# Three slots for the weight blocks of two passes, and another schedule for the gathers of the picked experts

## What was changed

There are three parts. First, from block 18 on, weight blocks go into three slots: the third, `u_third`, lies in the room of the hidden activations `hid`, which shrink in the two passes to what each pass needs. The load of block g+3 is issued where that of block g+2 was; it waits for the split of block g. Second, an activation column is gathered 56 sets ahead of its row instead of 32, so that the 24 more are fetched in the first blocks of the second pass (three per block, as before). Third, the blocks of the second pass from 198 on take 2.75 rows each instead of 2.5, so that 231 sets instead of 214 are done when the pass ends, and 281 instead of 298 are left for the output stage.

```diff
-ROW_LAG = 4
+LEAD = 56
...
-    return early + late * 5 // 2
+    return early + late * 11 // 4
...
+    cursor[0] = at_hid
+    hid_o = sb("hid_o", [128, 2, SP_T])
+    cursor[0] = at_hid
+    hid_f = sb("hid_f", [128, 2, TD])
+    u_third = sb("u_third", [128, D])
...
+    def u_slot(g):
+        return g % 2 if g < OWN0 else (g - OWN0) % 3
+    def u_of(g):
+        return u_third[:, :] if u_slot(g) == 2 else ur[:, u_slot(g), :]
+    def u_loads(g):
+        return sum(1 for j in range(g + 1) if u_slot(j) == u_slot(g))
+    def hid_of(g):
+        return hid[:, g % 2, :] if g < OWN0 else hid_o[:, g % 2, :] if g < DENSE0 else hid_f[:, g % 2, :]
...
     def split_high(e, g):
-        e.wait_ge(sem(f"u_in_{g % 2}"), (g // 2 + 1) * 16)
+        e.wait_ge(sem(f"u_in_{u_slot(g)}"), u_loads(g) * 16)
         need(e, "hidden", first(g - 1) if g >= 2 else 0)
-        nc.scalar.activation(uh[:, g % 2, :], ur[:, g % 2, :], ACT.Copy).then_inc(sem("u_hi"), 1)
+        nc.scalar.activation(uh[:, g % 2, :], u_of(g), ACT.Copy).then_inc(sem("u_hi"), 1)
...
+                    if g == DENSE0:
+                        e.wait_ge(sem(f"hid_out_{(g - 1) % 2}"), PK // 2 * 16)
...
                 for i in range(3 * (g - OWN_READY), 3 * (g - OWN_READY) + 3):
-                    if i < ACTS:
+                    if i < LEAD:
                         act_fetched(e, i)
...
         row_fetched(e, i)
-        if i + ACTS < PICKY * HK:
-            act_fetched(e, i + ACTS)
+        if i + LEAD < PICKY * HK:
+            act_fetched(e, i + LEAD)
...
             def block_in(g):
-                if g >= 2:
-                    sp.wait_ge(sem("u_lo"), g - 1)
+                if g == OWN0 + 2:
+                    sp.wait_ge(sem("keys_mm"), 3 * NQB)
+                elif g >= 2:
+                    sp.wait_ge(sem("u_lo"), g - 2 if g > OWN0 + 2 else g - 1)
...
             for g in range(NB):
-                if g + 2 < NB:
+                if g < OWN0:
                     block_in(g + 2)
+                if g == OWN0:
+                    block_in(g + 2)
+                if OWN0 <= g and g + 3 < NB:
+                    block_in(g + 3)
```

More of the change, by code:

```diff
@@ L256, in hymba_step_kernel @@
     hid = sb("hid", [128, 2, T])
+    cursor[0] = at_hid
[3 more added lines that the diff above has]
+    u_third = sb("u_third", [128, D])
+    assert at_hid + 2 * T * 4 >= cursor[0]
+    cursor[0] = at_hid + 2 * T * 4
     at_sel = cursor[0]
@@ L1440, in h_act @@
                     split_high(e, g + 2)
-                nc.scalar.activation(hid[:, g % 2, o:o + w], ps[:, h_bank(g, k), 0:w],
+                at = o - (SP_T if g >= DENSE0 else 0)
+                nc.scalar.activation(hid_of(g)[:, at:at + w], ps[:, h_bank(g, k), 0:w],
                                      ACT.Copy if g < NQB else ACT.Gelu_apprx_tanh).then_inc(sem("gelu"), 1)
@@ L1469, in split_low @@
         e.wait_ge(sem("u_hi"), g + 1)
-        nc.gpsimd.tensor_tensor(ul[:, g % 2, :], ur[:, g % 2, :], uh[:, g % 2, :].bitcast(F32), ALU.subtract).then_inc(sem("u_lo"), 1)
+        nc.gpsimd.tensor_tensor(ul[:, g % 2, :], u_of(g), uh[:, g % 2, :].bitcast(F32), ALU.subtract).then_inc(sem("u_lo"), 1)
     def dense_split_low(e, g):
@@ L1474, in dense_split_low @@
         e.wait_ge(sem("u_lo"), g)
-        nc.vector.tensor_tensor(ul[:, g % 2, :], ur[:, g % 2, :], uh[:, g % 2, :].bitcast(F32), ALU.subtract).then_inc(sem("u_lo"), 1)
+        nc.vector.tensor_tensor(ul[:, g % 2, :], u_of(g), uh[:, g % 2, :].bitcast(F32), ALU.subtract).then_inc(sem("u_lo"), 1)
     def operand_low(e, n):
@@ L1987, in block_in @@
             def block_in(g):
-                if g >= 2:
-                    sp.wait_ge(sem("u_lo"), g - 1)
+                if g == OWN0 + 2:
+                    sp.wait_ge(sem("keys_mm"), 3 * NQB)
+                elif g >= 2:
+                    sp.wait_ge(sem("u_lo"), g - 2 if g > OWN0 + 2 else g - 1)
                 if g < NQB:
-                    load(ur[:, g % 2, :].rearrange("p (c k) -> p c k", c=DC), wq[:, :, g * 128:(g + 1) * 128], f"u_in_{g % 2}")
+                    load(u_of(g).rearrange("p (c k) -> p c k", c=DC), wq[:, :, g * 128:(g + 1) * 128], f"u_in_{u_slot(g)}")
                 else:
-                    load(ur[:, g % 2, :], u_t[:, (g - NQB) % PK, :], f"u_in_{g % 2}")
+                    load(u_of(g), u_t[:, (g - NQB) % PK, :], f"u_in_{u_slot(g)}")
             for i, t in enumerate(ORD):
@@ L2039, in _ @@
                     if g < DENSE0:
-                        load(own_hidden(g - OWN0), hid[:, g % 2, 0:SP_T], f"hid_out_{g % 2}")
+                        load(own_hidden(g - OWN0), hid_of(g), f"hid_out_{g % 2}")
                     else:
-                        load(hid_d[g - DENSE0], hid[:, g % 2, SP_T:T], f"hid_out_{g % 2}")
+                        load(hid_d[g - DENSE0], hid_of(g), f"hid_out_{g % 2}")
                 if g == DENSE0 + 2:
```

## The computation

```python
def one_block(xt):                       # 128 tokens, D = 1024
    q = (xt @ w_q).reshape(128, 8, 2, 128)
    s = jnp.einsum('thpc,hpnc->thpn', q, keys)
    s1, i1 = lax.top_k(s[:, :, 0], 16)
    s2, i2 = lax.top_k(s[:, :, 1], 16)
...
    sc, pos = lax.top_k(cand, 16)
    eidx = jnp.take_along_axis(cidx, pos, axis=-1)
    gate = jax.nn.softmax(sc, axis=-1)
    act = jax.nn.gelu(jnp.einsum('thkd,td->thk', e_u[eidx], xt))
    w = gate * act
    return jnp.einsum('thk,thkd->td', w, e_v[eidx])
```

## The kernel as it stood

| | |
|---|---|
| Time, median of three runs | 3797.48 us (3795.67 to 3809.28) |
| Profiled execution: time, span | 3817.44 us, 3814.7 us |
| TensorE matmuls, busy | 3467.9 us, 91% of the span |
| VectorE, busy | 2333.4 us, 61% |
| GpSimd, busy | 1889.2 us, 50% |
| ScalarE, busy | 1125.3 us, 29% |
| HBM over the span | 188 GB/s |

### Profiler output for the unedited kernel

How to read it: one execution, slowest core, us unless ns; L and a number is a source line. 1 busy time by engine, 2 the same in 40 slices (tenths; PEclk the granted TensorE clock), 3 DMA queues, 4 the chain that set the end, 5 groups by cost and what they waited for, 6 DMA issues and landing times. The chain is left out here.

```text
span 3814.7 us, 48962 instructions
## 1 busy us (share of the span) xinstructions
PE 3467.9 (91%) x18442; PEld 2882.4 (76%) x18442; DVE 2333.4 (61%) x4168; ACT 1125.3 (29%) x2180; POOL 1889.2 (50%) x1430
## 2 busy tenths in 40 slices
PE   7999999999999999999999988888888888888888
PEld 5666567799877777778899987888877676776676
DVE  3333223411699787477788645655567777877786
ACT  2222212211232323366666522222222222222222
POOL 0000001011344444476776556777758888888861
PEclk9999999999999999999999999999999999999999
DMA  5000130111233334356687888888888888899894
GB/s 212 0 0 0 65 144 31 42 43 38 92 127 133 128 129 133 127 157 181 186 237 236 240 271 277 272 274 269 272 284 304 306 304 300 309 316 311 300 350 157
DMA packets 396628, 720.88 MB, mean 189 GB/s; under 512 B 188192, under 2 KB 206120, under 8 KB 395368
## 3 DMA queue, kind: packets, MB, share of 16 engines
q1 hardware_dynamic: 158696, 411.44, 31.2%
q0 software_dynamic: 90112, 268.76, 21.2%
q10 hardware_dynamic: 147600, 37.75, 4.3%
HBM read 598.47 MB, written 120.34 MB: 188 GB/s over the span
## 5 line engine op out<-in xcount | busy, mean ns | idle before, releaser
L1323 PE MATMUL ps<-xdh,uh 128*128 128x288 f32 x2304 | 696.4, 302 | 91.8 <-issue 91.0
L1714 POOL DMA_INDIRECT own_act<-hidden_of_own_tokens,where x512 | 636.7, 1244 | 154.6 <-issue 153.5
L1323 PE MATMUL ps<-xdl,uh 128*128 128x288 f32 x2304 | 690.7, 300 | 0.0
L1323 PE MATMUL ps<-xdh,ul 128*128 128x288 f32 x2304 | 690.2, 300 | 0.0
L1470 POOL TENSOR_TENSOR ul<-ur,uh 128x1024 fp32r<-128x1024 f32 x144 | 364.2, 2529 | 566.2 <-ACT uh L1381 566.2
L1381 ACT ACTIVATE uh<-ur 128x1024 fp32r<-128x1024 f32 x272 | 287.9, 1059 | 1085.6 <-DMA ur<-u_t 678.1
L1323 PEld LDWEIGHTS ps<-xdh,uh 128*128 128x128 f32 x2304 | 444.9, 193 | 105.3 <-issue 103.8
L1323 PE MATMUL ps<-xoh,uh 128*128 128x512 f32 x1152 | 459.4, 399 | 41.5 <-issue 40.5
L1323 PE MATMUL ps<-xol,uh 128*128 128x512 f32 x1152 | 451.7, 392 | 0.0
L1323 PE MATMUL ps<-xoh,ul 128*128 128x512 f32 x1152 | 451.0, 392 | 0.0
L1323 PEld LDWEIGHTS ps<-xdl,uh 128*128 128x128 f32 x2304 | 444.7, 193 | 0.6
(11 more groups left out here) (270 smaller groups left out, 5911.4 us busy)
## 6 DMA issues: line engine op xcount, KB each, us to landing
ur<-u_t SPq DMA_DIRECT2D x256, 512.0 KB, 4.1
vr<-v_w SPq DMA_DIRECT2D x128, 512.0 KB, 5.4
gates<-gs ACTq DMA_DIRECT2D x9, 4096.0 KB, 28.4
hidden_after_gelu<-hid SPq DMA_DIRECT2D x128, 288.0 KB, 3.7
act_in<-hidden_after_gelu SPq DMA_DIRECT2D x128, 288.0 KB, 5.8
gate_in<-gates SPq DMA_DIRECT2D x128, 288.0 KB, 6.7
hidden_of_own_tokens<-hid SPq DMA_DIRECT2D x128, 256.0 KB, 2.2
ur<-wq SPq DMA_DIRECT2D x16, 512.0 KB, 4.2
```

Of the source, the lines that this page charges most:

```text
L1323: i = nc.tensor.matmul(ps[:, h_bank(g, k), 0:w], lhsT, rhs, start=(m == 0), stop=(m == len(parts) - 1))
L1714: e.indirect_dma_start(own_act[:, t, c:c + 1], None, hid_own, bass.IndirectOffsetOnAxis(ap=where[:, t, 1, c:c + 1], axis=0), element_offse ...
```

## Measured

The edit saved 4.2% of the run time.

With the change the kernel takes 3638.45 us (median of three runs, 3638.43 to 3644.27), against 3797.48 us: a ratio of 0.9578, with a 95% interval of 0.9545 to 0.9611. The profiled execution took 3638.43 us, with a span of 3636.3 us. The profiled execution before (3817.44 us) was slower than its own median, so that the spans differ by more (178.4 us) than the medians do (159 us).

The account below looks back on a forecast made before the run. Each stage had another bound: TensorE nearly full with a load ring in the first pass, ring and GpSimd in the second, GpSimd in the output stage. 35 + 30 + 65 = 130 us, so 3668 us, range 3605 to 3740.

Parts of the forecast that it names:

- The ring of load and splits: First pass: a load issued one block earlier leaves the cycle of waits, gaining 35 us of TensorE's 41.5 us idle time.
- GpSimd's turn in the second pass: Second pass: at 2.75 rows GpSimd needs 7.9 us a block, so 34 more gathers fill most idle time freed.
- The prediction's way to a slower kernel: Second pass: GpSimd at 8.7 us a block costs 56 us, DMA engines return only 29 us: 3825 us; slower 0.05.
- The term of 30 us: Second pass: gain of 30 us left after 34 more gathers fill most of the idle time freed.
- 58 gathers fewer: Output stage: GpSimd loses 58 x 1.59 = 92 us of gathers; limited by the DMA engines, 65 us taken.
- The 24 activations fetched early: Output stage: 24 activations fetched ahead leave GpSimd's work there, counted at 1.59 us each.

## Review

### Why the prediction came near the time, and which steps of it were off

**The main cause.** The time fell by 4.2% because each weight block is now loaded one block earlier. With only that part of the change (the third buffer and the earlier load) the kernel took 3631.39 us against 3816.83 us on the same chip (0.9516), and 0.9541 of the time in a repetition; with the third buffer kept but the load issued where it was before, it took 3805.27 us against 3806.61 us (1.0004). The new schedule of the gathers alone gave 0.9909, and together with the earlier load nothing beyond it: 0.9584 beside 0.9541 on one chip, with overlapping intervals.

**The ring of load and splits, and why 35 us was half of it.** The prediction said that in the first pass the load of a block waits for an activation that stands behind the split of the block before, and took 35 us of TensorE's 41.5 us of idle time as the gain. The mechanism was right: the stage got 70.6 us shorter. What was mis-sized is the term, since it was taken from the idle column. The ring can be read from the trace before, in one turn (start, duration, engine; in brackets the idle time before and what ended it):

```profile
1300.85 1.06 ACT L1381 ACTIVATE uh<-ur 128x1024 fp32r<-128x1024 f32 x1 [4.59 <-DMA ur<-u_t]
...
1301.82 0.58 ACT L1441 ACTIVATE hid<-ps 128x512 f32<-128x512 f32 x1
...
1302.42 0.33 SPq L1929 DMA_DIRECT2D hidden_of_own_tokens<-hid  x1
...
1302.80 0.43 SPq L1929 DMA_DIRECT2D ur<-u_t  x1
...
1306.84 1.06 ACT L1381 ACTIVATE uh<-ur 128x1024 fp32r<-128x1024 f32 x1 [4.44 <-DMA ur<-u_t]
```

Split, activation, the store of the block, then the load, which lands some 4 us later and lets the next split start: 1306.84 - 1300.85 = 5.99 us per turn. A block is 24 matmuls, 0.227 us apart, so 5.45 us of work. The ring is 0.54 us longer than the work. 128 blocks of the pass would make 69 us of that, an estimate from one turn, beside the 70.6 us measured. From split to split, the mean of blocks 22 to 117 went from 6.10 to 5.52 us; blocks 118 to 125 gained nothing, and blocks 126 to 141 gained 0.96 us each. The idle column showed less because of how a stop looks in it:

```profile
1303.66 0.39 PE L1323 MATMUL ps<-xoh,ul 128*128 128x512 f32 x1
1304.48 0.47 PE L1323 MATMUL ps<-xoh,uh 128*128 128x512 f32 x1 [0.43 <-issue]
1304.78 0.40 PE L1323 MATMUL ps<-xol,uh 128*128 128x512 f32 x1
1305.02 0.40 PE L1323 MATMUL ps<-xoh,ul 128*128 128x512 f32 x1
```

Matmuls that follow each other start 0.227 us apart, yet each is drawn 0.39 us long. At the stop 0.82 us pass between two starts, so 0.59 us are lost; the column says 0.43 us, since the end of the last matmul hides 0.16 us. The matmul after the stop also takes 0.30 us to the next start instead of 0.227 us. Counted from start to start over these windows, the pass's matmuls lost some 77 us before and 10 us after. The busy times bear this out (the windows hold busy us and counts of PE, PEld, DVE, ACT and GpSimd, then TensorE's granted clock and the DMA; the first line is before, the second after):

```profile
960.00:1786.00 826.00, 772.63 (x3447) 622.51 (x3446) 635.67 (x2024) 312.92 (x539) 394.11 (x177) 0.99 0.41 133
```

```profile
960.00:1716.00 756.00, 751.15 (x3450) 622.61 (x3450) 632.87 (x2023) 311.90 (x536) 410.53 (x176) 1.00 0.45 145
```

Of the 70 us, 48.5 us are idle time (53.4 us before, 4.9 us after), and 21.5 us are "busy" time of the same matmuls. The Trainium skill says in "Perfetto Trace Analysis", section "Tensor Engine Instruction (MATMUL, LD_WEIGHTS)", that the profiler estimates the end of a TensorE instruction from its size and does not observe the array running empty; the 0.39 us beside a spacing of 0.227 us agrees with that. After the change the split waits for TensorE (381.4 us in the pass) and, but for one wait of 12.2 us, no longer for the load: the turn is 1307.46 - 1302.03 = 5.43 us, the work itself.

```profile
ACT uh L1404 <- PE ps L1346: 381.4, 105, 5.0
...
ACT uh L1404 <- DMA u_third<-u_t: 12.2, 1, 12.2
```

```profile
1302.03 1.06 ACT L1404 ACTIVATE uh<-ur 128x1024 fp32r<-128x1024 f32 x1 [2.47 <-PE ps L1346]
...
1302.99 0.57 ACT L1467 ACTIVATE hid_o<-ps 128x512 f32<-128x512 f32 x1
...
1307.46 1.06 ACT L1404 ACTIVATE uh<-u_third 128x1024 fp32r<-128x1024 f32 x1 [3.90 <-PE ps L1346]
```

**GpSimd's turn in the second pass.** The prediction said that at 2.75 rows and 2.75 activations per block GpSimd needs 7.9 us a block (5.5 gathers of 1.44 us) and so eats most of what the earlier load frees, which left 30 us. The pace was right: from 2300 to 2600 us the changed kernel ran 1840 matmuls, 48 a block, so 7.83 us a block; with the earlier load but 2.5 rows the same 300 us held 2000 matmuls, 7.20 us a block, which is 5 gathers of 1.44 us. GpSimd paces the later blocks in both; with 2.5 rows too its time is full, 236.91 us busy and 210 gathers at 0.30 us between two:

```profile
2300.00:2400.00 100.00, 91.63 (x664) 90.19 (x662) 59.10 (x50) 24.75 (x42) 78.97 (x70) 0.96 0.89 298
2400.00:2500.00 100.00, 94.89 (x681) 94.32 (x682) 61.63 (x51) 24.64 (x42) 78.36 (x72) 0.95 0.90 299
2500.00:2600.00 100.00, 89.31 (x655) 88.29 (x655) 60.93 (x50) 23.52 (x41) 79.57 (x68) 0.98 0.86 288
```

The prediction's way to a slower kernel let GpSimd set the pass at 8.7 us a block: the right engine at too high a price, since 7.83 us were measured. The gain of the pass was 52 us with the schedule and 110 us without it. The term of 30 us was 22 us too small, since it set the whole pass against the 7.9 us that a block took before between 2400 and 2700 us. In the first part of the pass GpSimd is not full (from 1770 to 2130 us after, 279.5 us busy and 134 gathers at 0.30 us between two, 320 us of 360), and the earlier load gave more: up to about block 200 the pass took 444 us for 3094 matmuls before and 414 us for 3053 after, some 24 us less for the same work (41 matmuls at 0.14 us). And between 2250 and 2400 us a block had taken 8.7 us before (829 matmuls in 150 us), which left room even at the slower turn.

**The output stage was counted as a gain.** The prediction gave 65 us for 58 gathers fewer there, and 53.4 us were measured, so its size was fair. But as a cause it failed: those gathers had only been moved ahead. With the earlier load alone the output stage is nearly as long as before (986 us against 991 us), and the second pass is so much shorter (908 to 910 us) that the total is no longer. On one chip the schedule took 46 us from the output stage and put 67 us onto the second pass. Only in the kernel with two slots, where GpSimd still had 61.4 us of waits for row slots to fill in the later part of the second pass, did the same schedule help (0.9909).

**The 24 activations fetched early are not free.** They were reckoned as pure relief of GpSimd, 24 gathers fewer where it is full. At three per block from block 148 on, the 24 more went into blocks 158 to 166, where GpSimd also makes half of the gate operands that TensorE waits for. Windows of 1800 to 1900 us, first with the earlier load alone, then with the whole change:

```profile
1800.00:1850.00 50.00, 48.71 (x373) 48.51 (x372) 44.71 (x51) 33.91 (x85) 43.61 (x34) 1.00 0.61 181
1850.00:1900.00 50.00, 50.00 (x386) 50.00 (x385) 47.20 (x55) 35.70 (x92) 41.33 (x28) 1.00 0.87 267
```

```profile
1800.00:1850.00 50.00, 46.05 (x352) 45.65 (x351) 43.54 (x46) 32.41 (x82) 43.92 (x37) 1.00 0.56 163
1850.00:1900.00 50.00, 42.73 (x320) 41.73 (x320) 46.51 (x47) 30.00 (x75) 42.10 (x39) 1.00 0.78 229
```

TensorE ran 759 matmuls in these 100 us without them and 672 with them. From the split of block 158 to that of block 174, every profiled kernel with the earlier load took 118.3 us with activations 32 ahead and 132.1 us with 56 ahead, at 2.5 rows as at 2.75: the 24 cost 13.8 us there. One such stop in the timeline of the changed kernel: a gather starts ahead of GpSimd's operands, and TensorE's four gate matmuls start once the first of the two can be done (the row itself names no releaser):

```profile
1864.73 0.94 POOL L1740 DMA_INDIRECT own_act<-hidden_of_own_tokens,where  x1 [0.30 <-issue]
...
1865.70 2.04 POOL L1505 TENSOR_TENSOR oneB<-plain,selT 128x512 fp32r<-128x512 f32 x2
...
1866.81 0.54 PEld L1386 LDWEIGHTS ps<-oneB,oneA 128*128 128x128 f32 x4 [1.68 <-issue]
```

With the earlier load and 2.75 rows but activations fetched 32 ahead, this stretch is as full as without the schedule (98.7 of 100 us), and the kernel took 0.9555 of the time before, no worse than the whole change.

**What stays open.** The second pass and the output stage together took 1894 to 1903 us in the profiled executions of the change, of the earlier load alone (twice), and of the two with one number of the schedule each, and 1917 us in the repetition of the change. In the later part of the second pass that is GpSimd's turn. In the output stage of the whole change it is not GpSimd alone: it waited 50.5 us for VectorE to free row slots (21.2 us before), VectorE waited 130.5 us for rows to land (164.5 us before), and the DMA engines were at 0.91. Which of the landing times, the slots and the DMA engines sets the pace there was not tried.

**How near the sum was.** 130 us were forecast and 159 us measured between the medians: 36 us missing in the first pass and 22 us in the second, and 12 us too many in the output stage, beside a profiled execution before that was itself 20 us above its median. That the sum came so near is in part luck: its largest term, the 65 us of the output stage, stands for a gain that the schedule did not bring beyond the earlier load, and what was counted too much there was made up by the other two terms, which were too small.

### What to carry to other kernels

Where loads, splits and activations wait for each other in a ring, compare the time of one turn (start to start of the same instruction) with the work of one block: the difference times the blocks is an estimate of what an earlier load can give, and TensorE's idle column understated it here at each stop. Issue the load so that its wait lies outside the ring; another buffer by itself did nothing here (1.0004). Work moved from one stage to another is a gain only if the engine that does it is idle where it goes to, and that has to be judged in the kernel as it is after the other parts of the change.

### What the runs showed of the hardware

In the changed kernel a gather took GpSimd nearly the same time for 128 values of 4 bytes as for 128 rows of 4 KB: 1.25 us on the mean for an activation column (512 of them, 638.8 us) and 1.27 us for a set of rows (275 of them, 350.4 us), and 0.30 us between two. In the first pass a matmul of 512 columns was drawn 0.39 us long, but the next one started after 0.227 us, at a granted clock of 1.00. The granted clock of the first pass rose from 0.99 to 1.00 (the level of 2.4 GHz throughout) when the stops went away; in the output stage, where stops remain, it was 0.94 before and 0.95 after.
